# Ring units of half the rows of two experts in 8 KB runs, used two at a time, in place of a quarter of the rows of four

## The diff under test

All but the first quad's units and the last quad's down units are cut another way: a unit is half of the rows of one kind for two experts, and for each partition that is two runs of 8 KB. TensorE waits for both units of a pair (experts 0 and 1, experts 2 and 3), works through half of the rows of all four experts, and gives two slots back at once. Where a half holds 512 rows, a partition has four neighbouring rows of it, so the rows of h are dealt to the partitions by `(p c)` over all 1,024: `turn(1, ...)` and `gather` read every eighth column of h (before: every second of a block of 256), the transposes of `hidden` read every fourth, and g_ffn and the router's weights are loaded in the same order. `turn(1, ...)` waits for both halves of its sum ahead of its first transpose. The filler matmuls between down units stay only where units are quarters; one filler matmul behind gate and behind up gives two slots back. The last step has code of its own outside the loops, so that its last down matrices keep quarter units.

```diff
--- before.py
+++ after.py
@@ -126,8 +126,8 @@
         edge = consts[:, C_EDGE:C_KEPT].rearrange("p (g t) -> p g t", g=POOL_GROUPS)
 
         small = routing[:, :].rearrange("p (i t e) -> p i t e", i=12, t=TILES)
-        r1_sb = routing[:, 0:32].rearrange("p (i c g) -> p i c g", i=4, c=2)
-        r2_sb = routing[:, 32:288].rearrange("p (g i c) -> p g i c", g=GROUPS, i=4)
+        r1_sb = routing[:, 0:32]
+        r2_sb = routing[:, 32:288].rearrange("p (g c) -> p g c", g=GROUPS)
         logits = routing[:, 0:128].rearrange("p (t n) -> p t n", t=TILES)
         shifted, shifted_exp, other_group = (
             routing[:, 128 + 8 * i:136 + 8 * i].rearrange("p (t n) -> p t n", t=TILES) for i in range(3))
@@ -227,9 +227,14 @@
         w_ple = a["w_ple_proj"][0].rearrange("(c p) n -> p c n", p=P)
 
 
-        w_gate, w_up = (a[n][0].rearrange("g (q e) (i p c) f -> (g q) i p e (c f)", e=QUAD, p=P, c=2)
+        w_gate, w_up = (a[n][0].rearrange("g (q e) (p i c) f -> (g q) i p e (c f)", e=QUAD, p=P, c=2)
                         for n in ("w_gate", "w_up"))
-        w_down = a["w_down"][0].rearrange("g (q e) (i p) n -> (g q) i p e n", e=QUAD, p=P)
+        w_down = a["w_down"][0].rearrange("g (q e) (p i) n -> (g q) i p e n", e=QUAD, p=P)
+
+
+        half_gate, half_up = (a[n][0].rearrange("g (q v e) (p i c) f -> (g q) i v p e (c f)", v=2, e=2, p=P, i=2)
+                              for n in ("w_gate", "w_up"))
+        half_down = a["w_down"][0].rearrange("g (q v e) (p i c) n -> (g q) i v p e (c n)", v=2, e=2, p=P, i=2)
         x_dram = a["x"][0].rearrange("(t p) n -> t p n", p=P)
         out_dram = out[0].rearrange("(t p) n -> t p n", p=P)
         p_dram = a["p"][0, 0].rearrange("(t p) n -> p t n", p=P)
@@ -237,6 +242,10 @@
         def ring_position(u, first_quad):
 
             return FIRST_EXPERT_UNIT + u + (sum(early > u for early in EARLY) if first_quad else 0)
+
+        def comes_by_part(stage, q, kind):
+
+            return (stage == "first" and q == 0) or (stage == "last" and q == QUADS_PER_STEP - 1 and kind == 2)
 
         def load_early(queue, which, experts, arrived):
 
@@ -295,34 +304,40 @@
             sp.dma_start(w_pool[:, :, :], a["w_pool"][0].rearrange("g c d -> c g d")).then_inc(small_in, 16)
             with nc.allow_non_contiguous_dma(reason="single values, a few hundred"):
                 sp.dma_start(pool_scale[:, :], a["pool_scale"][0].rearrange("(g d) -> d g", d=P)).then_inc(small_in, 16)
-                sp.dma_start(r1_sb, a["w_r1"][0].rearrange("(i p c) g -> p i c g", i=4, c=2)).then_inc(route_in, 16)
+                sp.dma_start(r1_sb, a["w_r1"][0].rearrange("(p c) g -> p (c g)", p=P)).then_inc(route_in, 16)
                 for g in range(GROUPS):
-                    sp.dma_start(r2_sb[:, g, :, :], a["w_r2"][0, g].rearrange("(i p c) e -> p i (c e)", i=4, c=2)
+                    sp.dma_start(r2_sb[:, g, :], a["w_r2"][0, g].rearrange("(p c) e -> p (c e)", p=P)
                                  ).then_inc(route_in, 16)
                 sp.dma_start(router_bias[:, 0:GROUPS], broadcast(a["b_r1"][0])).then_inc(route_in, 16)
                 sp.dma_start(router_bias[:, GROUPS:], broadcast(a["b_r2"][0].rearrange("g e -> (g e)"))
                              ).then_inc(route_in, 16)
-                for which, name in ((1, "g_ffn"), (2, "g_ple")):
-                    sp.dma_start(gains[:, which, :].rearrange("p (i c) -> p i c", c=2),
-                                 a[name][0].rearrange("(i p c) -> p i c", i=4, c=2)).then_inc(later_gains_in, 16)
+                sp.dma_start(gains[:, 1, :], a["g_ffn"][0].rearrange("(p c) -> p c", p=P)).then_inc(later_gains_in, 16)
+                sp.dma_start(gains[:, 2, :].rearrange("p (i c) -> p i c", c=2),
+                             a["g_ple"][0].rearrange("(i p c) -> p i c", i=4, c=2)).then_inc(later_gains_in, 16)
             sp.wait_ge(bias_in, 16)
...
-            def load_step(step, quad0, arrived, free, base, units=range(STEP_UNITS), first_quad=False):
+            def load_step(step, quad0, arrived, free, base, units=range(STEP_UNITS), stage="inner"):
                 for u in units:
                     q, i = divmod(u, QUAD_UNITS)
                     kind, part = divmod(i, 4)
-                    w = (w_gate, w_up, w_down)[kind]
-                    position = ring_position(u, first_quad)
+                    position = ring_position(u, stage == "first")
 
                     sp.wait_ge(free, step * STEP_UNITS + position - base + 1)
-                    sp.dma_start(expert_unit(position % RING), w[bass.ds(quad0 + q, 1), part][0]
-                                 ).then_inc(arrived[position % RING], 16)
+                    if comes_by_part(stage, q, kind):
+                        w = (w_gate, w_up, w_down)[kind]
+                        sp.dma_start(expert_unit(position % RING), w[quad0 + q, part]
+                                     ).then_inc(arrived[position % RING], 16)
+                    else:
+                        w = (half_gate, half_up, half_down)[kind]
+                        sp.dma_start(unit(position % RING).rearrange("p (e n) -> p e n", e=2),
+                                     w[bass.ds(quad0 + q, 1), part // 2, part % 2][0]
+                                     ).then_inc(arrived[position % RING], 16)
 
             in_ring = [u for u in range(STEP_UNITS) if u not in EARLY]
-            load_step(0, 0, slot_in, ring_free, 0, in_ring[:RING], True)
+            load_step(0, 0, slot_in, ring_free, 0, in_ring[:RING], "first")
 
...
-            load_step(0, 0, slot_in, ring_free, 0, in_ring[RING:], True)
-            with sp.Fori(1, STEPS) as step:
+            load_step(0, 0, slot_in, ring_free, 0, in_ring[RING:], "first")
+            with sp.Fori(1, STEPS - 1) as step:
                 load_step(step, step * QUADS_PER_STEP, slot_in, ring_free, 0)
+            load_step(STEPS - 1, (STEPS - 1) * QUADS_PER_STEP, slot_in, ring_free, 0, stage="last")
 
...
@@ -872,15 +888,20 @@
                 i, c2 = divmod(c, 2)
                 return v[:, t, 256 * i + c2:256 * i + 256:2]
 
+            def eighths(v, t, c):
+
+                return v[:, t, c:D:8]
+
             def turn(which, t, source):
 
                 for c in range(8):
-                    if c % 4 == 0 and which == 1:
-                        pe.wait_ge(summed, 2 * t + c // 4 + 1)
+                    if which == 1:
+                        if c == 0:
+                            pe.wait_ge(summed, 2 * t + 2)
                     elif c % 4 == 0:
                         pe.wait_ge(*((summed, 4 + t + 1), (copied_act, t + 1))[c // 4])
                     last = pe.transpose(psum[:, 4 + 2 * t + c // 4, P * (c % 4):P * (c % 4) + P],
-                                        pairs(source, t, c), ident)
+                                        (eighths if which == 1 else pairs)(source, t, c), ident)
                     if (which, t, c) == (1, 0, 0):
                         last.then_inc(ring_free, 1)
                     if c % 4 == 3:
@@ -889,7 +910,8 @@
             def stay_warm(bank, n):
 
                 for _ in range(n):
-                    pe.matmul(psum[:, bank, 0:P], filler, filler, start=True, stop=True)
+                    last = pe.matmul(psum[:, bank, 0:P], filler, filler, start=True, stop=True)
+                return last
 
...
@@ -1090,7 +1112,9 @@
             add_x(0, 1)
             pe.wait_ge(ple_sb, 2 * TILES)
 
-            def moe_step(step, s, arrived, free, base, first_quad=False):
+            def moe_step(step, s, arrived, free, base, stage="inner"):
+                first_quad = stage == "first"
+
                 def unit_in(u):
 
                     if first_quad and u in EARLY:
@@ -1120,10 +1144,28 @@
 
                     for c in range(4 * half, 4 * half + 4):
                         for t in range(TILES):
-                            last = pe.matmul(psum[:, 6 + half, P * (c % 4):P * (c % 4) + P], pairs(h_sb, t, c),
+                            last = pe.matmul(psum[:, 6 + half, P * (c % 4):P * (c % 4) + P], eighths(h_sb, t, c),
                                              select[:, t, :, :], start=(t == 0), stop=(t == 1))
                             if first_unit_used and c % 4 + t == 0:
                                 last.then_inc(free, 1)
+                    return last
+
+                def half_units(q, kind, half):
+
+                    slots = []
+                    for pair in range(2):
+                        position = ring_position(q * QUAD_UNITS + 4 * kind + 2 * half + pair, first_quad)
+                        pe.wait_ge(arrived[position % RING],
+                                   step * (16 * STEP_USES) + 16 * ((position - base) // RING + 1))
+                        slots += [unit(position % RING)[:, 0:2048], unit(position % RING)[:, 2048:]]
+                    return slots
+
+                def strips_of_half(bank, lhsT, slots, lo, start, stop):
+
+                    for e in range(QUAD):
```

(41 more changed lines are left out.)

## What the kernel has to compute

```python
# BATCH 1, SEQ 256, D_MODEL 1024, 4 groups x 8 experts = 32 experts, D_EXPERT 512, all float32
h = rms_norm(x, g_mix)                         # then z = h @ w_in, attention and a pooling mixer
x = x + concat(a, b) @ w_out
h = rms_norm(x, g_ffn)                         # (256, 1024)
gates = ...                                    # top-1 group, top-2 experts in it, from h @ w_r1, h @ w_r2
for g in range(4):                             # hier_moe
    a = einsum('td,edf->tef', h, w_gate[g])    # w_gate, w_up: (4, 8, 1024, 512)
    u = einsum('td,edf->tef', h, w_up[g])
    hid = silu(a) * u * gates[:, g, :, None]
    y = y + einsum('tef,efd->td', hid, w_down[g])   # w_down: (4, 8, 512, 1024)
x = x + y
gate = sigmoid(rms_norm(x, g_ple) @ w_ple_gate)
x = x + (p @ w_ple) * gate
out = rms_norm(x, g_final)
```

## Where the time went without the edit

| | before |
|---|---|
| median of 3 runs | 627.29 us (626.84 to 628.29) |
| span of the profiled execution | 628.1 us |
| PE busy | 503.0 us, 80% of the span |
| DVE, ACT, POOL busy | 68.5, 85.0, 20.8 us |
| moved | 223.72 MB, mean 356 GB/s |
| chain that ended last | DMA 44%, PE 43%, SyncE's queue 7% |

### One profiled run, no edit

How to read it: one execution, slowest core, us unless ns; L and a number is a source line. 1 busy time by engine, 2 the same in 40 slices (tenths; PEclk the granted TensorE clock), 3 DMA queues, 4 the chain that set the end, 5 groups by cost and what they waited for, 6 DMA issues and landing times.

```text
span 628.1 us, 7093 instructions
## 1 busy us (share of the span) xinstructions
PE 503.0 (80%) x3042; PEld 258.4 (41%) x3042; DVE 68.5 (11%) x195; ACT 85.0 (14%) x206; POOL 20.8 (3%) x38
## 2 busy tenths in 40 slices
PE   8999999999998975885588569856984598458695
PEld 8886555553543531541154115411540154015344
DVE  2002221440000000010001000100010001000223
ACT  5002132620011010010001000100010000000543
POOL 0107002000000000000000000000000000000000
PEclk9999999999998997999799878987998899879799
DMA  9997938559999999999999999999999999999201
GB/s 346 378 304 300 412 136 315 220 207 411 408 409 410 408 409 410 408 409 410 409 409 409 410 410 410 410 409 409 409 409 410 410 409 410 409 409 416 94 0 67
DMA packets 60695, 223.72 MB, mean 356 GB/s; under 512 B 7192, under 2 KB 7872, under 8 KB 59520
## 3 DMA queue, kind: packets, MB, share of 16 engines
q1 hardware_dynamic: 59104, 217.87, 87.6%
q0 software_dynamic: 1568, 5.52, 2.4%
HBM read 222.32 MB, written 1.06 MB: 356 GB/s over the span
## 4 chain that ended last, share of the span: by engine, by line
DMA 44%; PE 43%; SPq 7%; ACT 2%; issue 2%; DVE 2%; DVEq 0%; ACTq 0%
DMA ring<-in_w_up 22%; DMA ring<-in_w_down 15%; PE psum L1112 10%; DMA ring<-in_w_gate 7%; PE psum L910 7%; SPq L321 6%; PE psum L1221 5%; PE psum L949 5%; PE psum L1187 3%; PE psum L892 3%; PE psum L1123 3%; PE psum L914 2%; PE psum L1049 1%; PE psum L882 1%; DMA x_sb<-in_x 1%
## 5 line engine op out<-in xcount | busy, mean ns | idle before, releaser
L1112 PE MATMUL psum<-ring,bias_area 128*32 128x512 f32 x1488 | 204.9, 677 | 95.7 <-DMA ring<-in_w_up 56.5
L1112 PEld LDWEIGHTS psum<-ring,bias_area 128*32 128x32 f32 x1488 | 43.8, 118 | 212.4 <-issue 108.1
L892 PEld LDWEIGHTS psum<-hT 128*128 128x128 f32 x524 | 63.3, 199 | 24.0 <-issue 22.9
L892 PE MATMUL psum<-hT 128*128 128x128 f32 x524 | 68.1, 288 | 1.1 <-DVE hT L612 1.1
L910 PE MATMUL psum<-hT,ring 128*128 128x256 f32 x192 | 42.0, 380 | 0.8 <-ACT hT L401 0.8
L910 PEld LDWEIGHTS psum<-hT,ring 128*128 128x128 f32 x192 | 36.3, 190 | 6.3 <-ACT hT L401 1.0
L1123 PEld LDWEIGHTS psum<-pool_area,h_sb 128*128 128x128 f32 x256 | 31.9, 196 | 11.0 <-issue 11.0
L1187 PE MATMUL psum<-qk_area,pool_area 128*128 128x512 f32 x64 | 29.4, 601 | 7.2 <-DVE qk_area L813 7.2
L1123 PE MATMUL psum<-pool_area,h_sb 128*128 128x128 f32 x256 | 33.6, 285 | 0.2 <-DVE pool_area L798 0.2
L949 PE MATMUL psum<-ring,hT 128*128 128x512 f32 x64 | 30.0, 603 | 0.0
L1221 PE MATMUL psum<-ring,bias_area 128*128 128x512 f32 (+1 forms) x80 | 29.8, 536 | 0.0
(11 more groups left out here) (167 smaller groups left out, 267.5 us busy)
## 6 DMA issues: line engine op xcount, KB each, us to landing
ring<-in_w_down SPq DMA_DIRECT2D x32, 2048.0 KB, 23.7
ring<-in_w_gate SPq DMA_DIRECT2D x31, 2048.0 KB, 23.7
ring<-in_w_up SPq DMA_DIRECT2D x30, 2048.0 KB, 23.7
ring<-in_w_in SPq DMA_DIRECT2D x3, 2048.0 KB, 17.8
ring<-in_w_out SPq DMA_DIRECT2D x2, 2048.0 KB, 10.9
ring<-in_w_ple_gate SPq DMA_DIRECT2D x2, 2048.0 KB, 25.0
ring<-in_w_in SPq DMA_DIRECT2D x2, 1024.0 KB, 7.3
x_sb<-in_x SPq DMA_DIRECT2D x2, 512.0 KB, 3.8
```

The source lines that it names most:

```text
L892: pe.matmul(psum[:, bank, 0:P], filler, filler, start=True, stop=True)
L1112: last = pe.matmul(psum[SLOTS * e:SLOTS * e + SLOTS, bank, :], lhsT[:, SLOTS * e:SLOTS * e + SLOTS], w_u[e][part], start=start, stop=stop, ...
```

## Timing with the edit

Run time went down by 0.67%.

With the change the kernel takes 623.17 us (median of 4 runs, 622.96 to 624.33) against 627.42 us before; the ratio is 0.9933, 95% interval 0.9918 to 0.9947. That is 4.2 us faster, where 10.0 us were forecast, and outside the forecast range.

A forecast was written before the change was run, and what follows sets the result against it. Transfers were taken to set the pace from 141 to 560 us. From 627.3 us, 10.9 us came off for longer runs and 1.0 us was given back ahead of the stream and at the end: 617.4 us, range 614.0 to 622.5.

The forecast's parts named there:

- The rate of the stream: Steady stream after 141 us: 8 KB runs move 420 GB/s against 409.5, so 80 units save 10.9 us.
- The worry that the reading belonged to an emptying queue: Part of the 631 us case, chance 0.06: the 420 GB/s comes from an emptying queue, not the runs.
- The stride of the loads: In the gathers: strided reads of h slow them, named only within the 631 us case; no term in the sum.
- the unlikely case: 631 us, slower by over 0.2% at 0.06: emptying queue, lower PE clock, last down matrices 5 us late, slower gathers.
- Eight slots given back in twos hold enough ahead: Ring during the stream: slots returned in pairs still keep enough transfers ahead; no loss taken.
- TensorE has time to spare: From 141 to 560 us: PE's pair of units takes 3.8 to 7.3 us against 10 us landing, so PE keeps up.
- The turn of h: Ahead of the stream: the turn waits for both halves of the sum, 0.4 us allowed without a pricing row.
- A lower clock: Part of the 631 us case, chance 0.06: longer pauses between pairs lower PE's clock, last down matrices entered 5 us late.
- The tail: At the end: up's last pair 1.9 to 3.6 us longer behind its landing, mostly absorbed by four down units; about 0.6 us.

## Afterwards

### Why the prediction was wrong

The change is 4.2 us faster and not 10.0 us, because one half of it lengthened TensorE's weight loads where the transfers wait for TensorE. The gain from the longer runs, 11.1 us, came as forecast; reading h at every eighth column cost 7.2 us of it. Both are measured: with the runs of the changed kernel cut back to 4 KB it took 634.24 us, with its gather reading every second column again 615.98 us, and as it stands 623.17 us. A quad is four experts, and a unit is 2,048 KB of their weights, which fills one ring slot. The gather is the set of matmuls with which TensorE picks the tokens of a quad's experts out of h; it comes in two halves, one ahead of the quad's first weights and one behind the first quarter of its gate rows. Point by point:

- **The rate of the stream: right.** The forecast said that 8 KB runs raise the stream's rate. It read 420 GB/s from the only ring transfers of 8 KB runs in the old trace, in 4 us at the end of the stream, against 409.5 GB/s for 4 KB runs, and took 10.9 us for 80 units. The steady stream moves 421 GB/s, and undoing the run length alone, with units, pairs and the order of experts kept, costs 11.1 us. The worry that the reading belonged to an emptying queue was unfounded.
- **The stride of the loads: the step that failed.** To let a partition hold neighbouring rows, the kernel deals the columns of h by eights, and the gather's weight loads read them 32 bytes apart. The forecast priced that at nothing in its sum and named it only as one part of the unlikely case. The loads went from 196 to 333 ns, a half gather from 2.1 to 4.0 us, and two of them stand in the first quad ahead of the first slots given back. The transfers wait there: from 134 to 150 us they move 1.56 MB less than before, 3.7 us of stream. The same far stride put into the old kernel, with nothing else changed, made it 4.2 us slower (631.97 against 627.76 us).
- **"Eight slots given back in twos hold enough ahead": wrong in one place.** In the steady stream it holds: the engines stay busy and move 421 GB/s. In the second quad it does not. There TensorE comes from behind, the ring is full of units that it has not reached, and the queue of the changed kernel holds out until about 186 us. The next ring issue came at 178.5 us in the old kernel, at 182.2 us with slots given back in twos and the near stride, at 184.6 us with the far stride and single slots (quarter units) in the second quad, and at 189.9 us with twos and the far stride. The last is too late by 3.8 us of stream. So neither condition makes this hole alone: with the near stride it shrinks to a dip of 0.6 us (363 GB/s from 182 to 186 us), and with quarter units for the second quad, the far stride kept, it closes (409 GB/s). With twos and the far stride but runs of 4 KB it stays (270 GB/s from 186 to 194 us, where the old kernel moved 409). The kernel with quarter units took 619.61 us, 3.6 us less than the changed one, of which 1.5 us lie in the stream; behind the stream its turn ahead of the PLE gate ran at a granted clock of 1.00 and not 0.57. In the old kernel with the far stride the issue came at 186.2 us and 1.2 us of a dip opened, but there the granted clock had just fallen to 0.50 (1.2 GHz) for one unit's matmuls, which took 3.61 us where they took 1.92 us at 1.00.
- **"TensorE has time to spare": true of the steady stream, misapplied ahead of it.** From 240 us on the far stride keeps TensorE 12 us busier (225.4 against 213.2 us) and the rate stays the same. The four half gathers of the first two quads are the ones that count, by where the holes lie. The forecast had the needed rows: it said itself that TensorE's chain sets the time ahead of the stream, and of the stretch from 141 to 180 us, which it took as part of the stream, its own row has TensorE busy for 35.3 of 39 us. It then checked only the steady stream for what the change adds to TensorE.
- **The turn of h (its transposes) waiting for both halves of the sum, 0.4 us allowed: nearly nothing.** Its sixteen records take 2.16 us against 2.08, and its start is 0.23 us later, of which 0.22 us was already there 100 us earlier.
- **A lower clock, named as part of the unlikely case: there, and free.** From 240 to 560 us the granted clock was 0.84 on average in the changed kernel and 0.90 in the old one, with the transfers busy throughout in both.
- **The tail, 0.6 us allowed: nothing.** In both kernels the last down unit found TensorE waiting for it (0.77 us before, 0.57 us after).

The sum by runs: 11.1 us from the runs of 8 KB less 7.2 us from the stride is 3.9 us, against 4.2 us measured. The two early holes of the trace, 3.7 and 3.8 us, add up to 7.5 us against the 7.2 us that the stride cost, which ties the cost to those two places.

The two profiled spans, 628.1 and 621.3 us, differ by 6.8 us and so by more than the medians. The last scatter of the experts starts at 580.01 us before and 575.99 us after, 4.0 us apart, which is nearly all of the 4.2 us of the medians. The other 2.8 us lie behind it, and 2.0 us of them in the PLE gate. In the profile of the kernel before, the granted clock fell to 0.61 between 587 and 595 us, and its PLE gate took 29.6 us against 27.6 us in that of the kernel after. The old kernel with the far stride has the same code there and took 27.5 us, so these 2.0 us belong to the execution shown and not to the change.

The stride's cost in the gather fits a statement of the Trainium skill. Its page "Advanced Engine Details and Errata", section "SBUF Cachelines", has SBUF in lines of 16 bytes, with full performance where further accesses hit the same line, and a penalty where each access goes to another. By that rule every second fp32 column (two to a line) is at full speed and every eighth is not, and the trace agrees for the gather: 196 ns at 8 bytes, 333 ns at 32 bytes. It does not agree for the loads of the transposes, and there the measurement decides: those of the turn of h took 209 ns at 8 bytes and 193 ns at 32 bytes, and those of `hidden` 141 ns with neighbouring columns and 209 ns at 16 bytes. Why the transposes differ from the gather stays open.

### What to carry to other kernels

In this kernel a longer run in memory was paid for on chip: it put neighbouring rows into one partition, and TensorE then had to read the other operand at a wider stride. Price that instruction too, and look for the stretch in which its engine sets the pace, since the same 1.9 us for each half gather was free in the steady stream and cost 7.2 us in all in the first two quads. A ring given back in larger pieces is to be checked where the consumer comes from behind, not where it has caught up.

### What the runs showed of the hardware

- Transfers of 2,048 KB from HBM move 409 to 410 GB/s in runs of 4 KB for each partition and 421 to 422 GB/s in runs of 8 KB, with the 16 engines busy throughout in both cases. With two runs of 8 KB or four of 4 KB for the same units the kernel differs by 11.1 us over 80 units, 0.14 us a unit.
- In the gather, a weight load of 128 fp32 columns took 196 ns with the columns 8 bytes apart and 333 ns with the columns 32 bytes apart, in each of the kernels that had the one or the other. No stride between the two was run in the gather.
- In transposes the load did not follow this: 141 ns with neighbouring columns (before) and 209 ns with columns 16 bytes apart (after) for `hidden`; 209 ns at 8 bytes (before) and 193 ns at 32 bytes (after) for the turn of h.
